# Retention and latent-attention step on one core: squares of c_q one slot earlier, and a section's first product after seven row blocks of h

## The chip, the cores and the metric

The kernel runs on one core of one Trainium2 chip. The metric is the device time of one execution in microseconds (us). The kernel before was timed three times: 2451.93, 2450.89 and 2444.51 us, a median of 2450.89 us.

## The reference

One decoder layer is computed for a prompt of 2048 rows and for 8 decoding sequences of 8 rows (64 "sample" rows). One wide projection feeds two branches, whose outputs are gated, merged and projected back.

```python
h = rms_norm(x, norm_g)
z = h @ w_in
q_r, k_r, v_r, g_r, c_q, c_kv, k_pe, g_m, mg_r, mg_m = jnp.split(z, _in_split_points(), axis=-1)
...
ret_o, ret_state = ret_mixer(q_r, k_r, v_r)
ret_o = head_rms(ret_o).reshape(B, S, RET_WIDTH).astype(x.dtype) * jax.nn.silu(g_r)
...
c_q = rms_norm(c_q, q_norm_g)
q = (c_q @ w_uq).reshape(B, S, MLA_HEADS, MLA_NOPE + MLA_ROPE)
...
c_kv = rms_norm(c_kv, kv_norm_g)
```

Everything is float32. The kernel splits each operand of a product into a high and a low part and adds three products (hi·hi, hi·lo, lo·hi), so every operand needs a "low part" instruction, `low = x - hi`, ahead of the product that reads it. c_q has 384 columns; its norm needs the sum of their squares, which is what the change moves.

## The kernel before

The changed code lies in `front`, the first of the kernel's stages, which fills the span to about 1266 us. It does two things at once ("joint stage").

**The projection.** The rows of h are taken in four sections of 512 (the first also carries the 64 sample rows). For each section the 42 column tiles of `w_in` are multiplied in turn: TensorE (PE) runs 8 row blocks of the 1024-long inner dimension by three products each. A column tile takes two *slots* `g`; there are 84 slots to a section. The weights of a column tile are loaded to `w_raw`, rounded to `w_hi` by ScalarE (ACT, L623), and `w_lo` is made by VectorE (DVE, L865); PE waits for `w_lo` before the tile's first product. Finished banks are copied out (L881, or L885 with a gate), stored by SyncE's DMA queue (SP) to the DRAM tensor `zT`, and read back later.

**The tiles.** Behind the projection run 17 tiles of rows (16 of 128 prompt rows, four to a section, and one of the 64 sample rows), numbered here by prompt tile 0 to 15. Each tile does its work in steps `k`, one per slot, from k = -8 (loads) to k = 11. The next tile of a section begins ten slots later, so steps k = 7, 8 of the *older* tile stand in the same slots as k = -3, -2 of the next. Every engine has a function `tile(e, k)`; in a slot the older tile's step is written first. The sample tile's steps begin at the end of section 0: its k = -2 is slot 0 of section 1, its k = -3 the last slot (83) of section 0.

The steps that matter here:

- k = -4: SP loads the columns c_q, c_kv, v (to `zt`, L395 and L396) and `kp` (L397); GpSimd (POOL) multiplies q and k by the decay (L542).
- older tile, k = 7: POOL makes the low part of the state (`m_s_split`, L569); DVE makes `vs` (L888).
- older tile, k = 8, the *gating*: PE turns the normed output (L1245), DVE multiplies it by the gate (`m_zg`, L1004), ACT rounds it, POOL makes its low part (`m_a_lo<-m_zg`, L572).
- k = -2: POOL squares c_q (`csq`, L546), then makes the low part of q and k (`m_qk`, L548); DVE sums the squares over the three column blocks (`csr`, L910).
- k = -1: POOL makes the low part of c_q (`cg_lo`, L551).
- k = 0: PE turns v (L1159), waits for `csr`, turns c_kv (L1164) and sums `csr` by a product (L1166).
- k = 1: PE waits for `cg_lo` and multiplies c_q by `w_uq` (`m_uq_hi,m_cg_hi` in the trace).

All instructions of an engine run in the order in which they are written, and a wait holds what stands behind it.

**The change of section.** While PE ends a section's last column tile it also turns the next 512 rows of x in eight row blocks (`turn`, L1099). For each block ACT writes `h_hi` (L615) and DVE `h_lo` (L858). The blocks alternate between two banks: from the third on, `turn` waits for the `h_lo` two blocks before. DVE's eight `h_lo` are written at the end of slot 83, behind `tile` of that slot. The section's first product writes into the bank that the row blocks 0, 2, 4 and 6 used, and waits for `h_lo` of all eight.

Of the kernel before, what the change touches and what calls it, by code (L numbers as in the profile page):

```python
# [26 lines left out]
NKT = D_MODEL // P  # L27
# [82 lines left out]
def front(nc, T):  # L110
# [32 lines left out]
    def width(e):  # L143

        return NS if e == SAMPLE else P
# [12 lines left out]
    with ExitStack() as ctx:  # L158
# [89 lines left out]
        def done(eng, name, e):  # L248

            n = e + 1 - (name in only_prompt and e >= SAMPLE)  # L250
            if name in by_pair:
                n = n // 2
            if n > 0:
                eng.wait_ge(S[name], n)
# [259 lines left out]
        @block.gpsimd  # L514
        def _(g_):
            g_.memset(half[:], -0.5).then_inc(halves, 1)
            g_.memset(ones[:], 1.0).then_inc(memset, 1)
            g_.memset(all_ones[:], 1.0).then_inc(memset, 1)
            g_.memset(st[:], 0.0).then_inc(memset, 1)
            for x in (st_hi, st_lo):  # L520
                g_.memset(x[:].bitcast(F32), 0.0).then_inc(memset, 1)

            def power(s):
                g_.wait_ge(halves, 1)
                g_.wait_ge(mean, s + 1)
                if s == 0:
                    g_.tensor_tensor(rstd_x[0:NS, PER:PER + 1], ms[0:NS, PER:PER + 1], half[0:NS, 0:1], ALU.pow)
                else:
                    g_.wait_ge(scaled, PER * s + 1)
                g_.tensor_tensor(rstd_x[:, 0:PER], ms[:, 0:PER], half[:, 0:PER], ALU.pow).then_inc(rs, 1)  # L530

            def tile(e, k):
                w, sample = width(e), e == SAMPLE
                zqk, zcq = zt[:, 0:2 * RH, 0:w], zt[:, CQ:CK, 0:w]
                if k == -5:
                    g_.wait_ge(zin_qk, 96 * (e + 1))
                    g_.tensor_tensor(zs[:, :, 0:w], zs[:, :, 0:w], over_heads(sin[:, 0:w], 2 * RH), ALU.mult).then_inc(S["rots"], 1)  # L537
                elif k == -4:
                    done(g_, "rota", e)
                    if e == 0:  # L540
                        g_.wait_ge(consts, 128)
                    g_.tensor_tensor(zqk, zqk, decay_s[:] if sample else decay[:], ALU.mult).then_inc(S["rotd"], 1)  # L542
                elif k == -2:
                    g_.wait_ge(zin_c, 48 * (e + 1))
                    done(g_, "csr", e - 1)
                    g_.tensor_tensor(csq[:, :, 0:w], zcq, zcq, ALU.mult).then_inc(S["csq"], 1)  # L546
                    done(g_, "qkh", e)
                    g_.tensor_tensor(qk_lo[:, :, 0:w], zqk, qk_hi[:, :, 0:w].bitcast(F32), ALU.subtract).then_inc(S["qkl"], 1)  # L548
                elif k == -1:
                    done(g_, "cgh", e)  # L550
                    g_.tensor_tensor(cg_lo[:, :, 0:w], zcq, cg_hi[:, :, 0:w].bitcast(F32), ALU.subtract).then_inc(S["cgl"], 1)  # L551
                elif k == 0:
                    done(g_, "stats", e)
                    done(g_, "qe", e - 1)
                    done(g_, "cn", e - 1)
                    g_.tensor_tensor(rstd[0:w], stat[0:w], half[0:w, 0:2], ALU.pow).then_inc(S["cr"], 1)
                elif k == 2 and not sample:
                    done(g_, "a1", e)
                    g_.tensor_tensor(am[:], am[:], over_heads(keep[:], RH), ALU.mult).then_inc(S["amk"], 1)
                elif k == (2 if sample else 3):  # L560
                    done(g_, "ah", e)
                    g_.tensor_tensor(a_lo[0:w, :, 0:w], am[0:w, :, 0:w], a_hi[0:w, :, 0:w].bitcast(F32), ALU.subtract).then_inc(S["al"], 1)
                elif k == (26 if sample else 6):
                    done(g_, "hm", e)
                    done(g_, "on", e - 1)
                    g_.tensor_tensor(hr[0:w], hm[0:w], half[0:w, 0:RH], ALU.pow).then_inc(S["hr"], 1)
                elif k == 7 and not sample:
                    done(g_, "sh", e)
                    g_.tensor_tensor(st_lo[:], st[:], st_hi[:].bitcast(F32), ALU.subtract).then_inc(S["sl"], 1)  # L569
                elif k == (29 if sample else 8):  # L570
                    done(g_, "roh", e)
                    g_.tensor_tensor(ro_lo[:, :, 0:w], zg[:, :, 0:w], ro_hi[:, :, 0:w].bitcast(F32), ALU.subtract).then_inc(S["rol"], 1)  # L572
                if sample:
                    if k >= 6 and k % 2 == 0 and (k - 6) // 2 < UNITS:
                        masked_values((k - 6) // 2)

            def masked_values(j):

                h, u = divmod(j, 2)
                if j == 0:  # L580
                    done(g_, "vl", SAMPLE)
                    g_.wait_ge(st_v, 16 * SAMPLE)
                g_.wait_ge(s_up, j)
                rows = bc(row_of[:, 4 * u:4 * u + 4].rearrange("p (a b) -> p a b", b=1), NS, 4, RD)
                for out, src, by in ((vm_hi, v_hi, vm_h), (vm_lo, v_lo, vm_l)):
                    g_.tensor_tensor(out, bc(src[0:NS, h:h + 1].bitcast(F32), NS, 4, RD), rows, ALU.mult).then_inc(by, 1)

            power(0)
            for g in range(LAST):
                s = norm_slot(g, 3)  # L590
                if s is not None:
                    power(s)
                each_tile(g, tile)
                if g == LQ + 8:
                    done(g_, "o", LQ_TILE - 1)
                    for x in (v_hi, v_lo):
                        g_.memset(x[:].bitcast(F32), 0.0).then_inc(lq_nil, 1)
# [235 lines left out]
        def _(v):  # L833
# [62 lines left out]
            def tile(e, k):  # L896
# [6 lines left out]
                elif k == -4:  # L903
                    done(v, "rots", e)
                    done(v, "rotc", e)
                    v.tensor_tensor(zqk, zqk, zs[:, :, 0:w], ALU.add).then_inc(S["rota"], 1)
                elif k == -2:
                    done(v, "csq", e)
                    done(v, "kv", e - 1)
                    v.tensor_reduce(csr[:, 0:w], csq[:, :, 0:w].rearrange("p c t -> p t c"), AX.X, ALU.add).then_inc(S["csr"], 1)  # L910
# [140 lines left out]
            for g in range(LAST):  # L1051
                s, r = divmod(g, SLOTS)
# [6 lines left out]
                k = piece_at(g, 3)  # L1059
# [28 lines left out]
        def _(p):  # L1088
# [13 lines left out]
            def project(g):  # L1102
                s, r = divmod(g, SLOTS)
                if s >= SEC:
                    return
                c, h = divmod(r, 2)
# [6 lines left out]
                    p.wait_ge(w_los, i + 1)  # L1113
                if h == 0 or s == 0:
                    if s and c == 0:
                        p.wait_ge(h_los, NKT * (s + 1) + NKT)
                    else:
                        evicted(p, q - 3)
                for k in range(NKT) if s == 0 else range(4 * h, 4 * h + 4):
                    if g == 0:  # L1120
                        p.wait_ge(h_los, k + 1)
                    elif g == 1:
                        p.wait_ge(h_los, NKT + k + 1)
# [1355 lines left out]
```

## Time and profile before

| | |
|---|---|
| median of 3 runs | 2450.89 us (2444.51 to 2451.93) |
| profiled execution | 2450.32 us, of which the span is 2448.5 us |
| PE busy in the span | 2341.3 us, 96% |
| DVE, ACT, POOL busy | 57%, 46%, 27% |
| clock granted to PE, mean over the span | 0.98 of full |
| the stage `front` | to about 1266 us |

Shares are means over stages with different limits. PE is busy nearly all the time, so a microsecond is won or lost only where PE stands still or runs at the lower of its two clocks; of the other engines it matters only when they are late for PE.

### The profile page before, as it was taken

To read this page: it belongs to the slowest core of one execution; us is meant where nothing else is said; L and a number is where in the kernel's file an instruction comes from. 1 tells how busy PE (TensorE), PEld (TensorE's weight loads), DVE (VectorE), ACT (ScalarE), POOL (GpSimd) and SP (SyncE) were. 2 spreads that over 40 slices of the span, in tenths; PEclk is the share of its full clock that TensorE was granted. 3 is DMA by queue.
4 is the path that set the end of the run, shared out by engine and by line. 5 is a ranking of instruction groups with operands and counts; after the bars stand their busy time and mean duration, and the time that the engine had idled before them with its cause. 6 is when DMAs were issued, how large, how long until landed. Compare 5 with 4: busy or idle time off the path is not lost. (4 is left out here: it accounts for less than half of the span.)

```text
span 2448.5 us, 41028 instructions
## 1 busy us (share of the span) xinstructions
PE 2341.3 (96%) x14354; PEld 2074.9 (85%) x14354; DVE 1401.3 (57%) x2567; ACT 1115.3 (46%) x2367; POOL 657.6 (27%) x548
## 2 busy tenths in 40 slices
PE   6999999999999998999979999799999998999998
PEld 6999988788778887878868988699998897789897
DVE  4445544455434555345538999588888885333342
ACT  3234442245422454124437877388888884111111
POOL 0023412144301342013414766441000021323222
PEclk9999999999999999999989999799999999999999
DMA  7677876789677886567745445244444323655661
GB/s 208 197 207 213 225 204 199 218 221 244 196 233 209 217 253 197 171 183 193 212 147 208 152 143 162 66 126 124 105 107 102 87 72 90 192 169 155 170 182 53
DMA packets 487694, 417.13 MB, mean 170 GB/s; under 512 B 56129, under 2 KB 438850, under 8 KB 480322
## 3 DMA queue, kind: packets, MB, share of 16 engines
q1 hardware_dynamic: 294354, 305.70, 43.4%
q10 hardware_dynamic: 191408, 102.51, 15.8%
q0 software_dynamic: 1728, 6.29, 0.8%
q8 instruction: 116, 1.90, 0.3%
q14 instruction: 88, 0.72, 0.1%
HBM read 307.65 MB, written 144.49 MB: 185 GB/s over the span
## 5 line engine op out<-in xcount | busy, mean ns | idle before, releaser
L65 PE MATMUL a_bank<-a_h_hi,a_w_hi 128*128 128x512 f32 (+1 forms) x1640 | 593.9, 362 | 8.6 <-DVE a_h_lo L858 5.0
L67 PE MATMUL a_bank<-a_h_hi,a_w_lo 128*128 128x512 f32 (+1 forms) x1640 | 581.3, 354 | 0.0
L66 PE MATMUL a_bank<-a_h_lo,a_w_hi 128*128 128x512 f32 (+1 forms) x1640 | 580.8, 354 | 0.0
L65 PEld LDWEIGHTS a_bank<-a_h_hi,a_w_hi 128*128 128x128 f32 x1640 | 310.2, 189 | 51.9 <-issue 9.1
L67 PEld LDWEIGHTS a_bank<-a_h_hi,a_w_lo 128*128 128x128 f32 x1640 | 310.1, 189 | 41.1
L66 PEld LDWEIGHTS a_bank<-a_h_lo,a_w_hi 128*128 128x128 f32 x1640 | 311.0, 190 | 35.4
L623 ACT ACTIVATE a_w_hi<-a_w_raw 128x1024 fp32r<-128x1024 f32 x168 | 174.8, 1040 | 327.9 <-PE a_bank L67 317.4
L865 DVE TENSOR_TENSOR a_w_lo<-a_w_raw,a_w_hi 128x1024 fp32r<-128x1024 f32 x164 | 226.4, 1380 | 92.7 <-ACT a_w_hi L623 92.5
L2000 DVE TENSOR_TENSOR t_pt<-t_bank,t_pt 128x512 fp32r<-128x512 f32 (+3 forms) x320 | 188.8, 606 | 32.3 <-ACT t_pt L1938 28.4
L1952 ACT ACTIVATE t_prob<-t_bank,t_nm 128x512 f32<-128x512 f32 (+3 forms) x320 | 195.9, 624 | 15.4 <-DVE t_nm L2020 12.6
L1938 ACT ACTIVATE t_pt<-t_bank 128x512 fp32r<-128x512 f32 (+3 forms) x320 | 162.8, 539 | 33.2 <-PE t_bank L2097 27.6
L1475 POOL TENSOR_TENSOR p_nat<-p_lat,p_nat 128x1024 fp32r<-128x1024 f32 x64 | 152.7, 2389 | 62.9 <-DVE p_nat L1588 35.4
L2097 PE MATMUL t_bank<-k_ident,t_prob 128*128 128x128 f32 x1088 | 162.6, 275 | 3.4 <-DVE t_pt L2000 1.9
L881 DVE COPY a_zo<-a_bank 128x512 f32<-128x512 f32 (+1 forms) x85 | 50.8, 598 | 200.6 <-PE a_bank L67 200.6
L537 POOL TENSOR_TENSOR m_zs<-m_zs,m_sin 128x1024 f32<-128x1024 f32 (+1 forms) x17 | 41.4, 2435 | 412.6 <-DMA m_cs<-in_cs_pe 412.6
L2097 PEld LDWEIGHTS t_bank<-k_ident,t_prob 128*128 128x128 f32 x1088 | 126.8, 141 | 16.1 <-issue 7.0
L2015 DVE TENSOR_REDUCE t_mx<-t_bank 128x1 f32<-128x512 f32 x192 | 131.4, 684 | 11.7 <-PE t_bank L67 10.0
L2351 DVE TENSOR_TENSOR y_mm<-y_bank,y_mg 128x512 f32<-128x512 f32 (+1 forms) x64 | 44.8, 707 | 100.7 <-POOL y_m_lo L2290 45.9
L2309 ACT ACTIVATE y_m_hi<-y_mm 128x256 fp32r<-128x256 f32 (+1 forms) x64 | 27.2, 425 | 154.2 <-POOL y_mm L2288 154.2
L1739 PE MATMUL p_bank<-p_nat,p_pt 128*128 128x256 f32 x528 | 83.7, 302 | 5.5 <-POOL p_nat L1475 5.5
L1903 POOL DMA_DIRECT2D k_raw<-in_w_out x4 | 2.3, 580 | 317.8 <-PE t_bank L2112 316.1
L2112 PE MATMUL t_bank<-t_pt,k_vt 128*128 128x256 f32 x544 | 84.4, 291 | 1.0 <-DVE t_ot L2025 1.0
(386 smaller groups left out, 5358.3 us busy)
## 6 DMA issues: line engine op xcount, KB each, us to landing
a_w_raw<-in_w_in ACTq DMA_DIRECT2D x162, 512.0 KB, 4.9
between_zT<-a_zo SPq DMA_DIRECT2D x164, 256.0 KB, 2.4
between_LAT<-in_lat_pool SPq DMA_DIRECT2D x256, 128.0 KB, 2.9
p_lat<-between_LAT SPq DMA_DIRECT2D x64, 512.0 KB, 3.2
y_mg<-between_zT SPq DMA_DIRECT2D x112, 128.0 KB, 2.4
a_x<-in_x_prompt SPq DMA_DIRECT2D x16, 512.0 KB, 6.2
m_zt<-between_zT SPq DMA_DIRECT2D x16, 512.0 KB, 4.7
m_zs<-between_zT SPq DMA_DIRECT2D x32, 256.0 KB, 6.5
```

Source lines behind the costliest of these rows:

```text
L65: pe.matmul(out, lh, rh, start=start, stop=False)
L66: pe.matmul(out, lh, rl, start=False, stop=False)
L67: return pe.matmul(out, ll, rh, start=False, stop=stop)
L623: a.activation(w_hi[:, i % 2, :, 0:m], w_raw[:, i % 2, :, 0:m], ACT.Copy).then_inc(w_his, 1)
L865: v.tensor_tensor(low, w_raw[:, i % 2, :, 0:m], w_hi[:, i % 2, :, 0:m].bitcast(F32), ALU.subtract).then_inc(w_los, 1)
L1475: g.tensor_tensor(nat[t % 3][1][0:rows, 0:n], src, nat[t % 3][0][0:rows, 0:n].bitcast(F32), ALU.subtract).then_inc(S["nl"], 1)
L1938: a.activation(pt[:, c % 4, 0:n, 0], bk[:, 5 + c % 2, 0:n * P].rearrange("p (m q) -> p m q", q=P), ACT.Copy).then_inc(S["hi"], 1)
L1952: a.activation(prob[:, s, j, 0:n], bk[:, j, 0:n], ACT.Exp, bias=nm[:, s, e:e + 1], accum_out=total[:, h, t, first_k // G:first_k // G + 1] ...
L2000: v.tensor_tensor(pt[:, c % 4, 0:n, 1], bk[:, 5 + c % 2, 0:n * P].rearrange("p (m q) -> p m q", q=P), pt[:, c % 4, 0:n, 0].bitcast(F32), A ...
L2015: v.tensor_reduce(mx[:, s, j:j + 1], bk[:, j, 0:n * P], AX.X, ALU.max).then_inc(S["mxs"], 1)
L2097: i = p.transpose(bk[:, 5 + c % 2, m * P:(m + 1) * P], prob[:, g % 2, j, m * P:(m + 1) * P], ident[:])
L2112: i = p.matmul(bk[:, 7, 2 * P * e:2 * P * (e + 1)], vt[u][:, k0 + m], pt[:, c % 4, m].rearrange("p x q -> p (x q)"), start=(k0 + m == 0), ...
```

## The change

`csq` on POOL and `csr` on DVE move from step k = -2 to step k = -3, for all 17 tiles. And the first product of sections 1 to 3 waits for seven `h_lo`; the wait for the eighth moves to the eighth row block of that product. Nothing is added or removed.

```diff
@@ gpsimd tile
-                elif k == -2:
+                elif k == -3:
                     g_.wait_ge(zin_c, 48 * (e + 1))
                     done(g_, "csr", e - 1)
                     g_.tensor_tensor(csq[:, :, 0:w], zcq, zcq, ALU.mult).then_inc(S["csq"], 1)
+                elif k == -2:
                     done(g_, "qkh", e)
                     g_.tensor_tensor(qk_lo[:, :, 0:w], zqk, qk_hi[:, :, 0:w].bitcast(F32), ALU.subtract).then_inc(S["qkl"], 1)
@@ vector tile
-                elif k == -2:
+                elif k == -3:
                     done(v, "csq", e)
                     done(v, "kv", e - 1)
                     v.tensor_reduce(csr[:, 0:w], csq[:, :, 0:w].rearrange("p c t -> p t c"), AX.X, ALU.add).then_inc(S["csr"], 1)
@@ tensor project
                     if s and c == 0:
-                        p.wait_ge(h_los, NKT * (s + 1) + NKT)
+                        p.wait_ge(h_los, NKT * (s + 1) + NKT - 1)
                     else:
                         evicted(p, q - 3)
                 for k in range(NKT) if s == 0 else range(4 * h, 4 * h + 4):
+                    if s and c == 0 and k == NKT - 1:
+                        p.wait_ge(h_los, NKT * (s + 1) + NKT)
                     if g == 0:
```

Three places show what stands where now. First, POOL around prompt tile 5, the second of its section. Before, from the decay of k = -4 on:

```order
L542 TENSOR_TENSOR m_zt<-m_zt,m_decay 128x1024
L569 TENSOR_TENSOR m_s_split<-m_s,m_s_split 128x512
L572 TENSOR_TENSOR m_a_lo<-m_zg,m_a_hi 128x512
L546 TENSOR_TENSOR m_csq<-m_zt 128x384
L548 TENSOR_TENSOR m_qk<-m_zt,m_qk 128x1024
L551 TENSOR_TENSOR m_cg_lo<-m_zt,m_cg_hi 128x384
```

Now:

```order
L542 TENSOR_TENSOR m_zt<-m_zt,m_decay 128x1024
L570 TENSOR_TENSOR m_s_split<-m_s,m_s_split 128x512
L546 TENSOR_TENSOR m_csq<-m_zt 128x384
L573 TENSOR_TENSOR m_a_lo<-m_zg,m_a_hi 128x512
L549 TENSOR_TENSOR m_qk<-m_zt,m_qk 128x1024
L552 TENSOR_TENSOR m_cg_lo<-m_zt,m_cg_hi 128x384
```

The squares stand in front of the older tile's gating; `m_qk` and `cg_lo` still stand behind it. Second, DVE at the same tile, from the older tile's `vs` on. Before:

```order
L888 TENSOR_TENSOR m_vs<-a_bank,m_vs 128x8x64
L865 TENSOR_TENSOR a_w_lo<-a_w_raw,a_w_hi 128x1024
L885 TENSOR_TENSOR a_zo<-a_bank,a_sg 128x512
L1004 TENSOR_TENSOR m_zg<-a_bank,m_zg 128x512
L910 TENSOR_REDUCE m_csr<-m_csq 128x128
L865 TENSOR_TENSOR a_w_lo<-a_w_raw,a_w_hi 128x1024
```

Now:

```order
L889 TENSOR_TENSOR m_vs<-a_bank,m_vs 128x8x64
L911 TENSOR_REDUCE m_csr<-m_csq 128x128
L866 TENSOR_TENSOR a_w_lo<-a_w_raw,a_w_hi 128x1024
L886 TENSOR_TENSOR a_zo<-a_bank,a_sg 128x512
L1005 TENSOR_TENSOR m_zg<-a_bank,m_zg 128x512
L866 TENSOR_TENSOR a_w_lo<-a_w_raw,a_w_hi 128x1024
```

The sum has moved in front of one `w_lo`, one copy out and the gating. Third, DVE at the change from section 0 to section 1, where the sum is that of the sample tile (128x64). Before:

```order
L865 TENSOR_TENSOR a_w_lo<-a_w_raw,a_w_hi 128x1024
L906 TENSOR_TENSOR m_zt<-m_zt,m_zs 128x8x64
L858 SCALAR_TENSOR_TENSOR a_h_lo<-a_bank,a_gain,a_h_hi 128x512 x8
L865 TENSOR_TENSOR a_w_lo<-a_w_raw,a_w_hi 128x1024
L910 TENSOR_REDUCE m_csr<-m_csq 128x64
```

Now:

```order
L866 TENSOR_TENSOR a_w_lo<-a_w_raw,a_w_hi 128x1024
L907 TENSOR_TENSOR m_zt<-m_zt,m_zs 128x8x64
L911 TENSOR_REDUCE m_csr<-m_csq 128x64
L859 SCALAR_TENSOR_TENSOR a_h_lo<-a_bank,a_gain,a_h_hi 128x512 x8
L866 TENSOR_TENSOR a_w_lo<-a_w_raw,a_w_hi 128x1024
```

There the sum has moved in front of all eight `h_lo` of the new section.

## Rows read from the trace of the kernel before

**Rows 1.** The page's first part: busy us, share of the span, instructions of each engine.

```profile
PE 2341.3 (96%) x14354; PEld 2074.9 (85%) x14354; DVE 1401.3 (57%) x2567; ACT 1115.3 (46%) x2367; POOL 657.6 (27%) x548
```

**Rows 2.** PE's waits, 100 to 1250 us: us in total, times, longest.

```profile
PE a_bank L1164 <- DVE m_csr L910: 12.9, 7, 3.2
PE a_bank L65 <- DVE a_h_lo L858: 5.0, 3, 1.7
...
PE a_bank L65 <- DVE a_w_lo L865: 3.7, 7, 0.5
```

**Rows 3.** Timeline of PE, tiles 5 and 7: start, us, instruction, [idle before <-releaser].

```profile
542.28 0.44 PE L1164 MATMUL a_bank<-a_ident,m_zt 128*128 128x128 f32 x2 [1.18 <-DVE m_csr L910]
...
545.94 0.44 PE L65 MATMUL a_bank<-m_uq_hi,m_cg_hi 128*128 128x384 f32 x1
...
627.55 0.44 PE L1164 MATMUL a_bank<-a_ident,m_zt 128*128 128x128 f32 x2 [3.21 <-DVE m_csr L910]
```

**Rows 4.** Timeline of DVE at tile 5.

```profile
536.35 1.22 DVE L865 TENSOR_TENSOR a_w_lo<-a_w_raw,a_w_hi 128x1024 fp32r<-128x1024 f32 x1 [1.92 <-ACT a_w_hi L623]
...
541.64 0.59 DVE L910 TENSOR_REDUCE m_csr<-m_csq 128x128 f32<-128x384 f32 x1 [2.86 <-POOL m_csq L546]
542.15 2.86 DVE L865 TENSOR_TENSOR a_w_lo<-a_w_raw,a_w_hi 128x1024 fp32r<-128x1024 f32 x1
```

**Rows 5.** Timeline of POOL at tile 5.

```profile
534.23 1.31 POOL L569 TENSOR_TENSOR m_s_split<-m_s,m_s_split 128x512 fp32r<-128x512 f32 x1
539.51 1.30 POOL L572 TENSOR_TENSOR m_a_lo<-m_zg,m_a_hi 128x512 fp32r<-128x512 f32 x1 [3.98 <-ACT m_a_hi L655]
540.78 0.82 POOL L546 TENSOR_TENSOR m_csq<-m_zt 128x384 f32<-128x384 f32 x1
541.57 2.36 POOL L548 TENSOR_TENSOR m_qk<-m_zt,m_qk 128x1024 fp32r<-128x1024 f32 x1
543.89 2.00 POOL L551 TENSOR_TENSOR m_cg_lo<-m_zt,m_cg_hi 128x384 fp32r<-128x384 f32 x1
```

**Rows 6.** Timelines of DVE, POOL, SP and PE, change to section 1.

```profile
343.42 1.41 DVE L858 SCALAR_TENSOR_TENSOR a_h_lo<-a_bank,a_gain,a_h_hi 128x512 fp32r<-128x512 f32 x2 [2.63 <-ACT a_h_hi L615]
...
350.28 1.59 DVE L858 SCALAR_TENSOR_TENSOR a_h_lo<-a_bank,a_gain,a_h_hi 128x512 fp32r<-128x512 f32 x2 [0.69 <-ACT a_h_hi L615]
...
353.20 0.37 DVE L910 TENSOR_REDUCE m_csr<-m_csq 128x64 f32<-128x192 f32 x1
...
350.37 0.51 POOL L546 TENSOR_TENSOR m_csq<-m_zt 128x192 f32<-128x192 f32 x1 [8.21 <-DMA m_kp<-between_zT]
...
345.64 2.21 SPq L397 DMA_DIRECT2D m_kp<-between_zT  x1
...
344.32 0.63 PE L1099 MATMUL a_bank<-a_ident,a_x 128*128 128x128 f32 x4 [0.91 <-DVE a_h_lo L858]
...
352.01 0.47 PE L65 MATMUL a_bank<-a_h_hi,a_w_hi 128*128 128x512 f32 x1 [1.66 <-DVE a_h_lo L858]
```

**Rows 7.** Timelines of POOL, DVE and PE at tiles 4 and 8.

```profile
496.01 1.80 POOL L546 TENSOR_TENSOR m_csq<-m_zt 128x384 f32<-128x384 f32 x1 [2.19 <-DMA m_kp<-between_zT]
...
497.91 0.39 PE L65 MATMUL a_bank<-a_h_hi,a_w_hi 128*128 128x512 f32 x1
...
792.54 0.83 POOL L546 TENSOR_TENSOR m_csq<-m_zt 128x384 f32<-128x384 f32 x1 [2.05 <-DMA m_kp<-between_zT]
793.33 3.41 POOL L548 TENSOR_TENSOR m_qk<-m_zt,m_qk 128x1024 fp32r<-128x1024 f32 x1
...
792.57 1.88 DVE L865 TENSOR_TENSOR a_w_lo<-a_w_raw,a_w_hi 128x1024 fp32r<-128x1024 f32 x1 [4.55 <-ACT a_w_hi L623]
...
794.59 0.42 PE L65 MATMUL a_bank<-a_h_hi,a_w_hi 128*128 128x512 f32 x1
```

**Rows 8.** Windows: busy us of each engine, PE's granted clock, DMA share, GB/s.

```profile
628.00:633.00 5.00, 5.00 (x17) 4.01 (x18) 3.94 (x9) 0.47 (x2) 3.79 (x3) 0.66 0.73 209
352.00:358.00 6.00, 5.99 (x19) 4.80 (x20) 1.51 (x2) 0.69 (x3) 0.70 (x2) 0.72 0.72 198
```

## The prediction

> **What bounds the kernel now.** I read the page first: PE is busy 96% of the span [rows 1], so only PE's standstills and its lower clock can be won back. Then the list of what PE waited for while `front` runs. Three lines of it touch the change [rows 2]: `csr`, 12.9 us in seven waits; `h_lo` of the section starts, 5.0 us in three; and `w_lo`, 3.7 us in seven waits of up to 0.5 us. The last says that at those tiles `w_lo` has no slack at all: whatever is put in front of it on DVE, PE waits for. Then the timelines of DVE, POOL, SP and PE around three kinds of place: a tile with an older tile ahead of it (tile 5), the change of section, and the first tile of a section (tiles 4 and 8). The tempting sum is 12.9 us plus what the section starts give, some 15 us. The timelines say that it isn't to be had.
>
> **Tiles behind an older tile.** At tile 5 POOL is free of `m_s_split` at 535.54, then waits for the gating until 539.51, and only then squares c_q [rows 5]; DVE stands 2.86 us for it [rows 4], PE 1.18 us [rows 3]. With the squares ahead of the gating they run at 535.5 to 536.4, in POOL's idle time, at no cost; the c columns were there long before. The sum then starts at 536.4 and holds DVE for 0.51 us (541.64 to 542.15, rows 4), so `w_lo` starts at 536.9 instead of 536.35 and PE, which has no slack there, loses 0.55 us. The copy out and the gating behind it are as late, so POOL's low part of the gating starts at 540.05 instead of 539.51 and ends at 541.35. PE's wait at L1164 is gone.
>
> What is late next is `cg_lo`. It stands behind the gating and `m_qk` in POOL's order, as before, and between `m_qk` and `cg_lo` comes one `w_lo` of DVE: `m_qk` ends at 543.93, `w_lo`, started at 542.15, takes 2.86 us instead of the 1.22 us of the earlier one and ends at 545.01, and `cg_lo` takes 2.00 us, until 545.89 [rows 4, 5]. PE starts c_q's product at 545.94 [rows 3], right on its end. So before, PE's wait for `csr` only hid that `cg_lo` was due. Without it PE comes 0.8 us sooner and waits for `cg_lo` instead. `m_qk` now starts at 541.35 rather than 541.57 (0.55 us later gating, 0.8 us of squares out of the way), so `cg_lo` ends 0.2 us sooner, and that is all that PE gains: 0.2 us, not 1.18. At tile 7 the wait of 3.21 us [rows 3] moves in the same way, since the gating is in front of `cg_lo` there too. Of the seven waits of rows 2 all are at second or fourth tiles of a section, where the older tile has the same steps; I give each of the eight such tiles 0.2 us: **-1.6 us**. The bounds are 0 and the 12.9 us of rows 2. I take the lower end, because `cg_lo` ends 0.05 us before its user. The third tiles have no wait for `csr`, and nothing to win.
>
> **The section starts.** The last two `h_lo` take 1.59 us together, until 351.87, and PE starts at 352.01 [rows 6]. With one fewer to wait for PE starts about 0.8 us sooner; the eighth is needed 21 products later and is hidden. The bank of the product is free, since blocks 0, 2, 4 and 6 are done. Three starts: **-2.4 us** (bounds 0 and the 5.0 us of rows 2).
>
> **The sample tile at the change to section 1.** Here the move meets something that the other tiles don't have. The sum now stands in front of the eight `h_lo` [third place of the order]. It waits for the squares, and these wait for the columns: SP issues `kp` only at 345.64, behind a row of stores, and POOL squares at 350.37, after an idle of 8.21 us that this transfer ended [rows 6]. Before, nobody minded: DVE did the `h_lo` from 343.42 and summed at 353.20. Now DVE waits for squares that end at 350.88, sums for 0.37 us, and begins its first `h_lo` at about 351.3 instead of 343.42. PE can't go on, because from the third block on `turn` needs an `h_lo` (344.32 in rows 6), and the two banks hold two blocks. ACT's third `h_hi` waits for PE in turn. The whole chain of eight blocks, which takes until 352.01, starts 7.9 us later: **+7.9 us**. Nothing covers it: there are no other products to issue. The transfer doesn't move, as SP's queue is busy with its own stores and not waiting for DVE. The bounds are 0 (if the columns came before 342.9) and about 9 us (if they came 1 us later).
>
> **First tiles.** At tile 4 the squares wait for `kp` until 496.01 and at tile 8 until 792.54 [rows 7]. There DVE now waits in front of `w_lo`, and POOL goes from the squares straight to `m_qk`. At tile 8 before, `w_lo` was issued at 792.57, waited for the squares to end at 793.37, ran until 794.45, and `m_qk` was held until then: 3.41 us instead of 2.36 [rows 5, 7]. The two engines' instructions take turns, each some 1.1 us and 2.4 us long. Now `m_qk` comes first, at 793.3 to 795.7; `w_lo`, ready at 793.9 behind the sum, runs from 795.7 to 796.8, and PE, which started on it at 794.59, loses 2.2 us. At tile 4: squares until 496.84, `m_qk` until 499.2, `w_lo` until 500.3, PE's start was at 497.91: 2.4 us. Together **+4.6 us**. Their bounds: 1.1 us together if `w_lo` runs beside `m_qk`, 4.6 if not; rows 7 show not. Tiles 0 and 12 lose nothing in the same count: tile 0's `w_lo` ends behind `m_qk` as it did, and at tile 12 the columns are early enough.
>
> The Trainium skill, "SBUF — State Buffer", section "SBUF: two separate sides", says the same more sharply: VectorE with two SBUF operands and GpSimd take one port pair as a lock, for a whole instruction, whoever starts first, so being early on POOL is no gift to DVE. By it these 4.6 us stand; if the two could overlap, they would shrink to 1.1.
>
> **PE's clock.** After the 3.21 us wait of tile 7 PE runs with 0.66 of the clock in a stretch of 5 us, and after the section start with 0.72 in 6 us [rows 8]: 1.7 us each. The new standstill at the section change is longer than both and I charge it one such spell more; of the new ones at tiles 4 and 8 (2.4 and 2.2 us, shorter than 3.21) one in two; of the spells at tiles 7 and 11, whose wait shrinks to some 2.7 us, one in two goes; and of those at the other two section starts one. Net 0, within 3.4 us either way.
>
> **Sum.** -1.6 - 2.4 + 7.9 + 4.6 + 0 = +8.5 us on the profiled execution's 2450.32 us (span 2448.5 and 1.8 around it): **2458.8 us**. That is 7.9 us over the median of 2450.89, or 0.32%, just past the 0.3% (7.4 us) that a measurement of this kernel can tell from no change.
>
> **Rivals.**
> *The columns come in time.* If with the changed order the transfers of tiles 4, 8 and sample land before DVE reaches the sum (for the sample tile before 342.9, 7.4 us sooner than now), 12.5 us of the sum fall away: 2446.3 us, not slower. Against it: the idle of POOL ends with `kp` in all three rows, and none of SP's work is taken away.
> *POOL and DVE overlap.* If `w_lo` runs beside `m_qk`, tiles 4 and 8 cost 1.1 us, and `cg_lo` ends 1.1 us sooner, so that the eight tiles give about 0.8 us each more: 2458.8 - 3.5 - 6.4 = 2448.9 us, the same as before. Against it stand the lengths 2.86, 1.88 and 3.41.
> *The standstill costs more than its length.* If PE restarts at 1.2 GHz, turning the blocks becomes PE's own limit and tiles 4 and 8 each bring a spell: two to three spells more, 2458.8 + 1.7 x 3 = 2463.9 us. For it: the standstill is nearly three times as long as the wait of tile 7 that brought one. The Trainium skill, "TensorE: Matmul & The Clock Gate", section "HAM oscillation — how this bites in real kernels", warns of this: each wait between stretches of products is paid again in a slow start. Rows 8 agree behind waits of 3.21 and 1.66 us.
> *The change doesn't do what it says* at the section starts, the eighth block being waited for all the same: 2458.8 + 2.4 = 2461.2 us, which the forecast's own range holds.
>
> **How the numbers follow.** My forecast gets 0.74, the late restart 0.13, the columns in time 0.07, the overlap 0.06. The forecast itself lies at 2458.8 within some 4 us, from the clock's 3.4 and a microsecond of transfer: 2455 to 2463; about six in ten of that is beyond 0.3%. Slower: 0.74 x 0.6 + 0.13 = 0.57; same: 0.74 x 0.4 + half of the columns' case + the overlap = 0.39; faster: 0.04. For eight in ten the range goes from 2449, which takes in the overlap, to 2465.
>
> **What would show it.** Right: in PE's waits L1164 is gone and c_q's product waits for `cg_lo` some 0.6 us at tile 5 and 2.7 at tile 7; L1099 waits some 8.8 us once, at 344 us; L65 waits for `w_lo` some 2.3 us at tiles 4 and 8, and about 1.1 instead of 0.5 at tile 5; `h_lo` waits are 0.8 us. Wrong: `csr` of the sample tile ends before 344 us; `cg_lo` is done when PE comes; or PE's lower clock takes more than 5 us off or on.

## The result, and the profile after

The changed kernel takes 2455.61 us (median of 20 runs), the kernel before beside it 2451.65 us (20 runs): a ratio of 1.0018, with a 95% interval of 1.0010 to 1.0026. So it is slower by 4 us, which lies within the 0.3%. I had forecast 2458.8 us, slower by 0.32%: the direction is right, and the time lies in the stated range of 2449 to 2465, but the measured change is half of the forecast one. A time more than 0.3% slower, which I had called the likeliest (0.57), did not come. (One run of the changed kernel took 7949.65 us; it is left out of the ratio.) The profiled execution took 2457.95 us, its span 2456.2 us, 7.6 us more than the profiled execution before, so the two profiles show more than the medians. That gap is taken up below.

What PE waited for while `front` ran, of the changed kernel, from 100 to 1275 us (total, times, longest), against [rows 2]:

```profile
PE a_bank L1100 <- DVE a_h_lo L859: 12.6, 6, 9.0
PE a_bank L65 <- DVE a_w_lo L866: 11.5, 9, 2.6
PE a_bank L65 <- POOL m_cg_lo L552: 8.1, 6, 2.5
PE a_bank L65 <- DVE a_h_lo L859: 1.3, 3, 0.5
PE a_bank L65 <- DVE m_qt_lo L1010: 0.2, 1, 0.2
PE a_bank L65 <- DVE a_zo L886: 0.2, 1, 0.2
```

The waits for `csr`, 12.9 us before, are gone as announced. In their place PE waits 8.1 us for `cg_lo`; `w_lo` has gone from 3.7 to 11.5, and `turn` shows 12.6 us, of which one wait is 9.0. For `turn` the same list of before has

```profile
PE a_bank L1099 <- DVE a_h_lo L858: 4.7, 8, 0.9
```

Together the waits are 33.9 us instead of 26.3. PE's timeline shows where:

```profile
352.75 1.08 PE L1100 MATMUL a_bank<-a_ident,a_x 128*128 128x128 f32 x4 [9.01 <-DVE a_h_lo L859]
...
360.92 0.47 PE L65 MATMUL a_bank<-a_h_hi,a_w_hi 128*128 128x512 f32 x1 [0.23 <-DVE a_h_lo L859]
...
506.98 0.50 PE L65 MATMUL a_bank<-a_h_hi,a_w_hi 128*128 128x512 f32 x1 [2.61 <-DVE a_w_lo L866]
...
548.94 0.50 PE L65 MATMUL a_bank<-a_h_hi,a_w_hi 128*128 128x512 f32 x1 [1.04 <-DVE a_w_lo L866]
...
556.46 0.44 PE L65 MATMUL a_bank<-m_uq_hi,m_cg_hi 128*128 128x384 f32 x1 [0.49 <-POOL m_cg_lo L552]
...
641.42 0.69 PE L65 MATMUL a_bank<-m_uq_hi,m_cg_hi 128*128 128x384 f32 x1 [2.48 <-POOL m_cg_lo L552]
...
689.65 0.47 PE L65 MATMUL a_bank<-a_h_hi,a_w_hi 128*128 128x512 f32 x1 [0.52 <-DVE a_h_lo L859]
...
804.64 0.50 PE L65 MATMUL a_bank<-a_h_hi,a_w_hi 128*128 128x512 f32 x1 [2.19 <-DVE a_w_lo L866]
```

The 9.01 us are the change to section 1, 2.61 and 2.19 us the first tiles 4 and 8, 1.04 us the `w_lo` of tile 5, 0.49 and 2.48 us `cg_lo` at tiles 5 and 7. The section starts (360.92, 689.65) wait 0.2 to 0.5 us instead of 1.66. DVE, POOL and SP at the change of section, beside [rows 6]:

```profile
351.57 0.37 DVE L911 TENSOR_REDUCE m_csr<-m_csq 128x64 f32<-128x192 f32 x1 [10.45 <-POOL m_csq L546]
351.86 1.40 DVE L859 SCALAR_TENSOR_TENSOR a_h_lo<-a_bank,a_gain,a_h_hi 128x512 fp32r<-128x512 f32 x2
...
351.03 0.51 POOL L546 TENSOR_TENSOR m_csq<-m_zt 128x192 f32<-128x192 f32 x1 [8.55 <-DMA m_kp<-between_zT]
...
346.78 1.73 SPq L397 DMA_DIRECT2D m_kp<-between_zT  x1
```

It is read from below: SP issues `kp` at 346.78, its landing lets POOL square at 351.03, DVE has stood 10.45 us for the sum, and only then writes its first `h_lo`. DVE and POOL at tile 5, beside [rows 4, 5]:

```profile
547.15 0.60 DVE L911 TENSOR_REDUCE m_csr<-m_csq 128x128 f32<-128x384 f32 x1 [1.93 <-POOL m_csq L546]
547.66 1.22 DVE L866 TENSOR_TENSOR a_w_lo<-a_w_raw,a_w_hi 128x1024 fp32r<-128x1024 f32 x1
...
552.15 3.39 DVE L866 TENSOR_TENSOR a_w_lo<-a_w_raw,a_w_hi 128x1024 fp32r<-128x1024 f32 x1 [2.07 <-ACT a_w_hi L624]
...
546.28 0.84 POOL L546 TENSOR_TENSOR m_csq<-m_zt 128x384 f32<-128x384 f32 x1
550.83 1.29 POOL L573 TENSOR_TENSOR m_a_lo<-m_zg,m_a_hi 128x512 fp32r<-128x512 f32 x1 [3.71 <-ACT m_a_hi L656]
552.08 2.38 POOL L549 TENSOR_TENSOR m_qk<-m_zt,m_qk 128x1024 fp32r<-128x1024 f32 x1
554.42 1.98 POOL L552 TENSOR_TENSOR m_cg_lo<-m_zt,m_cg_hi 128x384 fp32r<-128x384 f32 x1
```

The squares run in POOL's idle time, but `m_qk` and `cg_lo` still come behind the gating, with a `w_lo` of DVE between them: it is issued at 552.15, ends 1.1 us after `m_qk`, and `cg_lo` ends at 556.40. PE starts at 556.46.

### The profile page after: what moved, and what is told of

Read it like the earlier page. It is cut to its first block and busy times, and to the rows that moved or that the text cites. A ratio compares the mean times of both kernels' runs of the same rounds, so it can differ in the third digit from the quotient of the medians.

```text
span 2456.2 us, 41028 instructions
## 1 busy us (share of the span) xinstructions
PE 2342.5 (95%) x14354; PEld 2078.1 (85%) x14354; DVE 1402.9 (57%) x2567; ACT 1114.8 (45%) x2367; POOL 652.6 (27%) x548
## 5 line engine op out<-in xcount | busy, mean ns | idle before, releaser
L65 PE MATMUL a_bank<-a_h_hi,a_w_hi 128*128 128x512 f32 (+1 forms) x1640 | 592.1, 361 | 13.0 <-DVE a_w_lo L866 11.5
L65 PEld LDWEIGHTS a_bank<-a_h_hi,a_w_hi 128*128 128x128 f32 x1640 | 309.3, 189 | 56.2 <-DVE a_w_lo L866 16.1
L866 DVE TENSOR_TENSOR a_w_lo<-a_w_raw,a_w_hi 128x1024 fp32r<-128x1024 f32 x164 | 233.3, 1422 | 86.8 <-ACT a_w_hi L624 86.7
L1941 ACT ACTIVATE t_pt<-t_bank 128x512 fp32r<-128x512 f32 (+3 forms) x320 | 162.5, 538 | 32.9 <-PE t_bank L2100 27.1
L2100 PEld LDWEIGHTS t_bank<-k_ident,t_prob 128*128 128x128 f32 x1088 | 126.8, 141 | 15.4 <-issue 6.8
L1582 DVE TENSOR_TENSOR p_lt<-p_bank,p_lt 128x512 fp32r<-128x512 f32 x144 | 83.7, 619 | 1.5 <-ACT p_lt L1507 1.3
```

The lines of the kernel that those rows point to most:

```text
L65: pe.matmul(out, lh, rh, start=start, stop=False)
L866: v.tensor_tensor(low, w_raw[:, i % 2, :, 0:m], w_hi[:, i % 2, :, 0:m].bitcast(F32), ALU.subtract).then_inc(w_los, 1)
L1582: v.tensor_tensor(lt[s][1][:, c, 0:w], bk[:, c, 0:w], lt[s][0][:, c, 0:w].bitcast(F32), ALU.subtract).then_inc(S["ltl"], 1)
L1941: a.activation(pt[:, c % 4, 0:n, 0], bk[:, 5 + c % 2, 0:n * P].rearrange("p (m q) -> p m q", q=P), ACT.Copy).then_inc(S["hi"], 1)
L2100: i = p.transpose(bk[:, 5 + c % 2, m * P:(m + 1) * P], prob[:, g % 2, j, m * P:(m + 1) * P], ident[:])
```

## The experiments

Theory A is the prediction's: four independent prices (tiles behind an older one, section starts, sample tile, first tiles), each made by what stands behind a waiting instruction. The rivals are that one of the prices is nothing, or that the prices don't add up because a wait in one place covers another or the clock gives it back. To weigh the last, this table sets three things of each profiled execution side by side: PE's waits in `front`; what PE lost there to its lower clock (the sum of 1 minus the granted clock over windows of 1 us, from 100 us to the last product of c_q; a *spell* below is a stretch at the half clock that costs 1.7 us); and the time from the first product of c_q to the last. The medians of before beside them were 2451.23 to 2451.66 us.

| kernel | median us (runs) | ratio, 95% interval | waits | lost to clock | first to last |
|---|---|---|---|---|---|
| before | 2451.65 (20) | | 26.3 | 11.9 | 1065.5 |
| changed | 2455.61 (20) | 1.0018 (1.0010 to 1.0026) | 33.9 | 11.9 | 1071.3 |
| section starts alone | 2444.32 (12) | 0.9974 (0.9962 to 0.9985) | 23.1 | 6.8 | 1057.4 |
| sample tile alone | 2460.10 (8) | 1.0040 (1.0026 to 1.0053) | 34.5 | 13.7 | 1072.3 |
| first tiles alone | 2454.85 (12) | 1.0013 (1.0003 to 1.0023) | 30.1 | 15.4 | 1072.7 |
| changed, all eight `h_lo` | 2457.44 (12) | 1.0021 (1.0008 to 1.0035) | 35.6 | 10.2 | 1070.7 |
| changed, sample tile back | 2448.82 (12) | 0.9985 (0.9972 to 0.9998) | 27.1 | 3.4 | 1059.3 |
| changed, only behind an older tile | 2440.34 (6) | 0.9952 (0.9933 to 0.9971) | 21.4 | 5.1 | 1054.3 |
| changed, sums back | 2432.73 (5) | 0.9925 (0.9912 to 0.9938) | 17.6 | 3.4 | 1048.8 |
| that, `cg_lo` early | 2425.04 (5) | 0.9894 (0.9874 to 0.9913) | 12.8 | 0 | 1039.7 |

Take waits and clock from the last column and 1024 to 1029 us are left in every row. Part of that spread is counting twice: in the three rows with the 9 us wait, 2.4 to 3.8 us of the clock's loss lie in time in which PE stood anyway, and are in both columns. Counted once, 1027 to 1029 us are left. So to about 1 us to either side these two are what the executions differ by in `front`. Each row is one execution; the clock's part differs between executions of the same kernel (see "Both kernels again").

**Section starts alone.** The kernel before with the third part of the diff only.

```diff
-                        p.wait_ge(h_los, NKT * (s + 1) + NKT)
+                        p.wait_ge(h_los, NKT * (s + 1) + NKT - 1)
...
+                    if s and c == 0 and k == NKT - 1:
+                        p.wait_ge(h_los, NKT * (s + 1) + NKT)
```

> The kernel before with the section's first product waiting for seven row blocks alone; squares and sum stay at k = -2. Theory A (the two edits are independent, and this one saves PE what the profile after shows, 1.66 to about 0.5 us at each of three starts): about 3 us less than before, 2448 to 2449, ratio near 0.9987; the waits of L1164 for the sum stay at 12.9 us. Rival B (the earlier start only moves the wait to the eighth block or to the next weights, or the gain in the changed kernel came from the late section start): no change, ratio 1.000, and h waits of L65 at 5 us or a new wait inside the product.

It is faster by 0.26%, some 6 us, and not 3. The waits fell by 3.1 us, as theory A has it (PE's `a_h_lo` at L65: 1.9 us in three). The rest of the difference between the two profiled executions is the clock. Windows of 6 us behind its three section starts:

```profile
352.00:358.00 6.00, 5.06 (x24) 4.11 (x25) 3.01 (x4) 2.94 (x5) 2.35 (x3) 1.00 0.51 149
677.00:683.00 6.00, 5.48 (x25) 4.52 (x25) 2.44 (x3) 2.12 (x3) 0.00 (x0) 1.00 0.55 162
974.00:980.00 6.00, 6.00 (x28) 4.99 (x27) 1.92 (x2) 1.06 (x1) 0.00 (x0) 1.00 0.69 224
```

All three show a granted clock of 1.00 (third from the right); behind the first start it was 0.72 before [rows 8]. In that execution of before, each of the three waits of 1.66 us had a spell of 1.7 us on top; here, with waits of 0.5 to 0.8 us, none has.

**Sample tile alone, and sample tile back.** Once the kernel before with only the sample tile's square and sum at k = -3, once the changed kernel with only them back at k = -2 (on DVE; the same on POOL).

```diff
-                elif k == -2:
+                elif k == (-3 if sample else -2):
                     done(v, "csq", e)
```

```diff
-                elif k == -3:
+                elif k == (-3 if not sample else -2):
                     done(v, "csq", e)
```

> The kernel before with square and sum moved to k = -3 for the sample tile alone. Theory A: the whole 7 to 9 us of loss by itself, 2459 to 2460, ratio 1.003, with one wait of some 9 us of the row blocks for h_lo near 344 us and PE at half clock behind it. Rival B (a hold there is caught up later, since transfers and stores go on in the meantime): within 2 us of before.

> The changed kernel with square and sum of the sample tile alone back at k = -2, behind the eight h_lo of section 1. Theory A (the sum, held by the late columns, holds h_lo and with it PE, some 8 us): the 9.0 us wait of the row blocks at 352 us goes back to 0.9, and the time falls by about 7 us against the changed kernel, to 2448 to 2449, some 0.1% under the kernel before. Rival B (the loss comes from the other sixteen tiles, squares that run at another time beside VectorE's work): the time stays within 2 us of the changed kernel's 2455.6.

The first is 0.40% slower than before, the second 6.8 us faster than the changed kernel. Of the first, from the list of PE's waits:

```profile
PE a_bank L1101 <- DVE a_h_lo L860: 12.3, 7, 9.0
```

The 9.0 us stand there with nothing else of the change, and with the sample tile back they are gone from the changed kernel (4.7 us in eight, none over 0.9). This price is settled, and theory A has it right.

**First tiles alone.** The kernel before with square and sum at k = -3 for tiles 0, 4, 8 and 12.

```diff
-                elif k == -2:
+                elif k == (-3 if not sample and prompt(e) % PER == 0 else -2):
                     done(v, "csq", e)
```

> The kernel before with square and sum moved to k = -3 at the first tile of each section alone (tiles 0, 4, 8, 12). Theory A: w_lo waits of 2.2 to 2.6 us at tiles 4 and 8 and none new at 0 and 12; 4.6 to 8 us over before, 2456 to 2459, the upper end if each wait brings a stretch at half clock. Rival B (the two engines' work overlaps and only the wait for the squares counts): 1 us over before, ratio under 1.001.

Slower by 0.13%, 3.6 us in the medians and less than expected. POOL and DVE at tile 4 there:

```profile
493.94 0.83 POOL L547 TENSOR_TENSOR m_csq<-m_zt 128x384 f32<-128x384 f32 x1 [1.98 <-DMA m_kp<-between_zT]
494.73 2.38 POOL L550 TENSOR_TENSOR m_qk<-m_zt,m_qk 128x1024 fp32r<-128x1024 f32 x1
...
494.80 0.60 DVE L912 TENSOR_REDUCE m_csr<-m_csq 128x128 f32<-128x384 f32 x1 [5.33 <-POOL m_csq L547]
495.32 2.86 DVE L867 TENSOR_TENSOR a_w_lo<-a_w_raw,a_w_hi 128x1024 fp32r<-128x1024 f32 x1
```

`m_qk` begins at 494.73 and ends at 497.11; `w_lo`, issued at 495.32, ends at 498.18, some 1.1 us later, and PE waits 2.0 us for it. The wait at tile 8 is 1.9 us. Theory A's mechanism holds; the price is 3.9 us of waits.

**Only behind an older tile.** The changed kernel with square and sum of the sample tile and of the first tiles back at k = -2.

```diff
-                elif k == -3:
+                elif k == (-3 if (not sample and prompt(e) % PER) else -2):
                     done(v, "csq", e)
```

> The changed kernel with square and sum moved only at the twelve tiles that have an older tile ahead; the first tile of each section and the sample tile keep k = -2. Theory A (the first tiles cost 4.6 us because the squares, held by late columns, let the low part of q and k take the port before w_lo): 4 to 7 us under the run with the sample tile alone put back (2448.8), 2442 to 2445, and no w_lo wait above 1.1 us. Rival B (these 2.2 to 2.6 us waits would be waited for elsewhere): within 2 us of 2448.8.

0.48% faster than before, and 8.5 us below the kernel with only the sample tile back, more than the 4 to 7 us that theory A expected. Between these two profiled executions the waits for `w_lo` fell from 11.3 to 6.7 us, the 4.6 us of tiles 4 and 8, and the time from first to last by 5.0 us; the rest of the 8.5 is not explained by them. Beside the section starts alone (0.26% faster) the twelve tiles bring some 0.2%: the waits are 1.7 us shorter (23.1 to 21.4) and the clock's loss about as much (6.8 to 5.1).

**All eight `h_lo`.** The changed kernel without its third part, the other half of the first experiment.

```diff
-                        p.wait_ge(h_los, NKT * (s + 1) + NKT - 1)
+                        p.wait_ge(h_los, NKT * (s + 1) + NKT)
...
-                    if s and c == 0 and k == NKT - 1:
-                        p.wait_ge(h_los, NKT * (s + 1) + NKT)
```

> The changed kernel without the edit at the section starts: the first product waits for all eight h_lo again, square and sum at k = -3. Theory A (the two edits add): the changed kernel's 2455.6 plus the 6.4 us that the section edit alone gave, 2460 to 2462, ratio 1.004; waits of L65 for h_lo back at 1.66 us at two starts at least, with half clock behind them. Rival B (the section edit gives nothing beside the held section start, so the whole loss is the squares' and was 4 us all along): 2455 to 2457.

2457.44 us: below theory A's 2460 to 2462 and closer to the rival's 2455 to 2457. The wait for `h_lo` at the starts is back at 5.0 us in three, but the kernel is only 1.8 us slower than the changed one by the medians, where the section starts alone had brought 7.3. The half clock that theory A wanted behind the starts is missing too: all three waited 1.65 to 1.66 us, and the granted clock behind them stayed at 1.00. Windows behind the starts of sections 2 and 3:

```profile
687.00:693.00 6.00, 5.83 (x26) 4.86 (x27) 1.33 (x3) 0.69 (x3) 0.00 (x0) 1.00 0.69 207
983.00:989.00 6.00, 5.22 (x23) 4.35 (x24) 1.86 (x2) 1.28 (x2) 0.00 (x0) 1.00 0.66 203
```

So in the changed order the edit at the starts had no spells to save in this execution, only waits. The four parts taken alone, -0.26, +0.40, +0.13 and -0.22% (the last is the experiment before less the section starts), make +0.05%, against +0.18% for the whole; with an interval of 0.1 to 0.2% to either side of each this decides nothing, and that the parts add up to the microsecond isn't shown.

**Sums back.** The changed kernel with the sum on DVE back at k = -2 for all tiles, the squares on POOL still at k = -3.

```diff
@@ vector tile
-                elif k == -3:
+                elif k == -2:
                     done(v, "csq", e)
```

> The changed kernel with the sum (VectorE) back at k = -2 for all tiles; the squares (GpSimd) stay at k = -3, in front of the older tile's gating. Theory A (what costs is the sum's place on VectorE, in front of w_lo, gating and h_lo; what caps the gain is cg_lo behind the gating): no wait for the sum at L1164, w_lo waits back to some 0.5 us, no long wait at 352 us; PE still waits for cg_lo, about 0.5 us at tile 5 and 2 us at tile 7; each second and fourth tile gains about 0.8 us and the section starts 3: some 9 us under before, 2442 to 2443, ratio 0.996. Rival B (the squares on GpSimd at their new time take VectorE's port and cost as much as they save): no better than 2449, ratio 0.999 or more, with w_lo waits above 1 us at the second and fourth tiles.

0.75% faster than before, and faster than theory A expected, since only 3.4 us are lost to the clock. PE's waits in it:

```profile
PE a_bank L65 <- POOL m_cg_lo L553: 6.8, 6, 2.1
PE a_bank L1101 <- DVE a_h_lo L860: 4.7, 8, 0.9
PE a_bank L65 <- DVE a_w_lo L867: 3.6, 7, 0.5
PE a_bank L65 <- DVE a_h_lo L860: 1.9, 3, 0.8
PE a_bank L1168 <- DVE m_csr L912: 0.6, 2, 0.3
```

So beside the section starts, the gain came with the move on POOL and the cost with the move on DVE: with the sum where it was, neither `h_lo` nor `w_lo` stands behind a wait for the columns, and PE waits only 0.6 us for `csr`.

**`cg_lo` early.** That kernel with `cg_hi` (ACT) and `cg_lo` (POOL) of the twelve tiles behind an older one in front of the older tile's gating too, at its k = 8. If `cg_lo` is what really limited these tiles, its 6.8 us go.

```diff
@@ gpsimd tile (low_cg holds the lines of k == -1; has_older: any prompt tile but a section's first)
+                if k == 8 and not sample and has_older(e + 1):
+                    low_cg(e + 1)
...
-                elif k == -1:
-                    done(g_, "cgh", e)
-                    g_.tensor_tensor(cg_lo[:, :, 0:w], zcq, cg_hi[:, :, 0:w].bitcast(F32), ALU.subtract).then_inc(S["cgl"], 1)
+                elif k == -1 and not has_older(e):
+                    low_cg(e)
```

> The kernel with the squares alone moved (2432.7), and at the twelve tiles behind an older one also the high and the low part of c_q, which now stand in front of the older tile's gating on ScalarE and GpSimd. Theory A (cg_lo behind the gating is what PE waits for once the sum is there in time; with it early nothing is late there): the 6.8 us of waits for cg_lo are gone and the time is 5 to 7 us less, 2426 to 2428, ratio 0.990. Rival B (the next thing in the chain is as late: the weights' low part, held by GpSimd's earlier work, or the gating): within 2 us of 2432.7, the waits named anew.

2425.04 us, 1.06% faster than before: the fastest of all, and 7.7 us under the experiment before it. Its waits in `front`, and POOL at tile 5:

```profile
PE a_bank L1117 <- DVE a_h_lo L876: 4.7, 8, 0.9
PE a_bank L65 <- DVE a_w_lo L883: 4.0, 8, 0.5
PE a_bank L1184 <- DVE m_csr L928: 2.2, 3, 1.0
PE a_bank L65 <- DVE a_h_lo L876: 1.9, 3, 0.8
```

```profile
529.73 1.16 POOL L539 TENSOR_TENSOR m_cg_lo<-m_zt,m_cg_hi 128x384 fp32r<-128x384 f32 x1 [0.96 <-ACT m_cg_hi L667]
531.97 1.29 POOL L584 TENSOR_TENSOR m_a_lo<-m_zg,m_a_hi 128x512 fp32r<-128x512 f32 x1 [1.08 <-ACT m_a_hi L667]
533.21 3.40 POOL L561 TENSOR_TENSOR m_qk<-m_zt,m_qk 128x1024 fp32r<-128x1024 f32 x1
```

No wait for `cg_lo` is left; of its 6.8 us, 2.0 come back as waits for `csr` and `w_lo`, so the waits are 4.8 us shorter. None is above 1.0 us, and from 100 us to the last product of c_q PE runs at its full clock throughout. Of the 25.8 us that its stretch from first to last product is shorter than before, 13.5 are waits and 11.9 are clock.

**Both kernels again.** Two more profiled executions of each, unchanged, to see what repeats.

> The kernel before once more, unchanged. Its profiled execution was 1.3 us below the median of 20 and that of the change 2.3 us above it, which is half of the 7.6 us between the two profiles. Theory A: PE's waits in front repeat within 0.3 us in total (26.3 us), and what differs between two executions is in how much time PE runs at its lower clock (11.9 us lost in front in the first profile, 8 to 16 here), with most stretches at the same places, right behind PE's waits. Rival: PE's waits themselves scatter by 2 to 4 us from one execution to the next.

> As the other repetition of the kernel before: theory A has 26.3 us of waits in front again and the lower clock's share moving; the rival has waits that scatter by 2 to 4 us.

> The changed kernel once more, unchanged. Theory A: PE's waits in front repeat (33.9 us within 0.3), 7.6 us more than before, and the median lies only 4 us higher because on the mean PE loses less time to its lower clock in front than before, since the section starts no longer bring a stretch: 6 to 12 us lost here. Rival: the waits scatter by 2 to 4 us, and the 4 us of the medians are simply the mean of them.

> As the other repetition of the changed kernel: theory A has 33.9 us of waits in front again and 6 to 12 us lost to the lower clock; the rival has waits that scatter by 2 to 4 us.

Waits: 26.3, 26.4 and 30.0 us before, 33.9, 32.8 and 32.5 us now. Lost to the clock: 11.9, 11.9 and 11.9 us before, 11.9, 8.5 and 6.8 us now. Medians of eight runs: 2451.17 and 2452.01 us before, 2453.41 and 2451.32 us now. Theory A had waits that repeat within 0.3 us and a clock that moves. Of the changed kernel this holds to within 1.4 us. Of the kernel before, the third execution has a wait of 2.9 us for `w_lo` (below) and one of 1.0 us for `qt_lo` that the first has not, which is the rival's scatter; and its clock's loss, which theory A let go from 8 to 16 us, was the same each time, though not at the same places. Windows of the first profiled execution of the changed kernel:

```profile
347.00:359.00 12.00, 6.25 (x32) 6.20 (x32) 3.94 (x6) 2.62 (x4) 1.73 (x2) 0.57 0.42 117
508.00:512.00 4.00, 4.00 (x15) 3.17 (x13) 1.83 (x2) 1.38 (x2) 1.01 (x1) 0.57 0.94 261
641.00:645.00 4.00, 3.58 (x13) 3.48 (x14) 1.19 (x8) 0.00 (x0) 1.02 (x2) 0.57 0.92 267
805.00:809.00 4.00, 4.00 (x12) 3.14 (x11) 2.01 (x3) 1.95 (x3) 1.01 (x1) 0.57 0.81 228
```

and of its third:

```profile
347.00:359.00 12.00, 6.50 (x32) 6.36 (x32) 3.94 (x6) 2.74 (x4) 1.73 (x2) 0.57 0.37 103
508.00:512.00 4.00, 4.00 (x23) 3.23 (x22) 3.27 (x10) 1.25 (x4) 0.70 (x1) 1.00 0.88 251
641.00:645.00 4.00, 4.00 (x21) 3.55 (x21) 1.98 (x6) 3.01 (x5) 0.00 (x0) 1.00 0.52 153
805.00:809.00 4.00, 4.00 (x24) 3.57 (x22) 1.09 (x8) 0.00 (x0) 0.70 (x1) 1.00 0.88 257
```

The stretch behind the 9 us standstill is in all three executions (ten of its twelve microseconds at the half clock, some five of them while PE stood). Those behind the waits of tiles 4, 7 and 8 are in the first alone, though the third waits there nearly as long (2.03, 2.48 and 2.01 us).

## Why the prediction had the direction and too large a size

- **Tiles behind an older one**, forecast -1.6 us: measured -1.7 (12.9 us of `csr` gone, 8.1 us of `cg_lo` new, and the six waits for `w_lo` some 0.5 us longer each, 3.1 us). That eight times 0.2 us comes so close is in part luck: tiles 5, 7, 9, 11 and 13 gave 0.2 us each, but tile 3 gave 0.6, tile 15 0.1 and tile 1, which had no wait for `csr`, nothing. The reading that `cg_lo` is next, 0.05 us behind, was right: 0.49 and 2.48 us were measured where 0.6 and 2.7 were forecast, and with `cg_lo` moved as well its wait was gone. The 0.8 us by which PE was to come sooner is too much by the prediction's own rows, 1.18 less 0.55; but the gain of 0.2 us does not rest on it.
- **Sample tile**, forecast +7.9 us: `turn` waits 7.9 us more (4.7 to 12.6), and its longest wait is 9.0 us where I had named 8.8. It stands with this one part moved, and goes with it.
- **First tiles**, forecast +4.6 us with 2.4 and 2.2 at tiles 4 and 8: measured 2.61 and 2.19 in the first execution, 2.18 and 1.12 in the second, 2.03 and 2.01 in the third. The rule of the Trainium skill ("SBUF — State Buffer", "SBUF: two separate sides"), that the shared port pair is held for a whole instruction, agrees with the trace here: `w_lo` beside `m_qk` took 2.86 us instead of 1.22 and ended 1.1 us behind it. The rival in which the two overlap is out.
- **Section starts**, forecast -2.4 us: mis-sized. The waits fell from 5.0 to 1.3 us in the first profile and to 1.8 and 1.3 in the others, -3.2 to -3.7 us, while the prediction took off 0.8 us at each. With the section starts alone they also fell by 3.1 us, 1.0 us at each; the rest is the first start, which in the changed order has hardly anything to wait for.
- **PE's clock**, forecast "Net 0, within 3.4 us either way": this is the step that failed. In the pair of profiled executions it is indeed 0 (11.9 us each). Over three executions it is -2.9 us on the mean (11.9 before; 11.9, 8.5, 6.8 now). By places, as means of three: behind tiles 7 and 11, where I let 1.7 us go, 4.0 went; at the starts of sections 2 and 3, where I let 1.7 go too, 2.8; the new waits of tiles 4 and 8, charged 1.7, brought 0.6; and the standstill, charged 1.7, brought 4.0. But of the 5.1 us counted behind the standstill 2.3 to 3.0 lie in time in which PE stood, and cost nothing beyond the wait. Without them the clock took 11.6 us from PE's work before and 6.5 us now: -5.1 us on the mean, where the forecast was 0 within 3.4. Why so many spells went is open. At tiles 7 and 11 the wait fell from 3.2 to 2.5 us, and over all profiled executions the shorter one seldom brings a spell (last section). Both starts run without one, as they do with the section starts alone; but with all eight `h_lo` they ran without one too.

Together: waits +6.7 us (the mean of 33.9, 32.8 and 32.5 against the two executions of before without the chance wait) and, with nothing counted twice, clock -5.0 us against the same two, so +1.7 us. The time from the first product of c_q to the last is 2.3 us longer in these executions (0.9 us if the third of before is taken in). The medians differ by 4.0 us, and those of the repetitions by 2.1 and 0.0. So the waits, forecast at +8.5 us, came to +6.7, and most of the rest of the difference is the term that was put at 0. The other part of the gap between the profiles, 7.6 us, and the medians is chance: the execution of before was 1.3 us below its median, that of the change 2.3 us above its own. The rival "the standstill costs more than its length" named the right place: the stretch behind 9 us is there each time, three times as long as the one behind the first section start of before, and the blocks turn slowly (1.08 us instead of 0.63). But over the whole of `front` the two or three spells more that it asked for are not seen. What stays open is whether the whole is 0.09% or 0.18% slower: the repetitions of eight runs gave 1.0014 (0.9999 to 1.0030) and 1.0009 (0.9995 to 1.0022), and those of the unchanged kernel against itself 1.0009 and 0.9999.

## What to carry to other kernels

Moving an instruction ahead is two edits where two engines are involved: here the producer's move into idle time brought the gain, and the consumer's move, which put a wait for a DMA in front of work that PE needs, the loss; try them apart. Before a wait is counted as won, look at how late the next operand of the same engine is: here it came 0.05 us before its user, and the wait changed its name. And price a wait with the clock behind it, from more than one execution: of the best version's gain in `front` nearly half was clock.

## What the runs showed of the hardware

*Whether a stretch at the half clock follows a wait of 2 us is not fixed.* Counted over every profiled execution, before and changed and the experiments, it came behind the 9 us standstill each time (5 of 5), behind the 3.2 us waits of tiles 7 and 11 each time (12 of 12), behind waits of 2.5 us at the same tiles in 3 cases of 12, behind section starts with 1.66 us in 10 of 18 (seven of nine in the three executions of the kernel before), and behind section starts with 0.5 to 0.8 us in none of 22. The length of the wait alone doesn't order them: 1.66 us brought it more often than 2.5; but at a section start several shorter waits of `turn` stand ahead of the one of 1.66 us. What else decides wasn't tried. The Trainium skill ("TensorE: Matmul & The Clock Gate", "HAM oscillation — how this bites in real kernels") tells of a kernel that pays a slow start again behind each of its waits of some 3 to 5 us; the runs agree for the long standstill and the waits of 3.2 us, and only in part for the shorter ones.

*A stretch at the half clock also came without a wait.* In the kernel before, one of 6.8 us begins at 390.0 us (3.4 of the 11.9 us lost), though PE had not waited since 352 us; just before, it had run products of 64 and 8 columns for 3 us. In the three executions of the changed kernel one begins at 397.9 to 399.1 us, less than 2 us behind the same products, with no wait of PE since 361 us. The two repetitions of the kernel before have none there. So not all of the clock's loss stands behind a wait; whether these products bring it wasn't tried.

*About a microsecond between two operands decides which engine goes first.* In [rows 7] POOL's squares at tile 4 began at 496.01 us, 0.12 us behind DVE's `w_lo` (issued at 495.89), and PE did not wait. In the third execution of the kernel before the squares began at 497.09, 1.03 us ahead of `w_lo`, and POOL and DVE met the other way round:

```profile
497.88 2.35 POOL L548 TENSOR_TENSOR m_qk<-m_zt,m_qk 128x1024 fp32r<-128x1024 f32 x1
...
498.12 3.18 DVE L865 TENSOR_TENSOR a_w_lo<-a_w_raw,a_w_hi 128x1024 fp32r<-128x1024 f32 x1 [4.55 <-ACT a_w_hi L623]
```

`m_qk` began 0.24 us before `w_lo` was issued, `w_lo` ended 1.1 us behind it, and PE waited 2.9 us, as in the changed kernel. That the columns stood earlier against `w_lo` made this place slower.

*A sum was not held up.* `csr` was issued beside a running `m_qk` (494.73 and 494.80 at tile 4 of the experiment with the first tiles alone) and took 0.60 us, as long as at tile 5 of the changed kernel, where POOL stood idle meanwhile (547.15). `w_lo`, which reads two operands from SBUF where the sum reads one, took 2.86 us beside the same `m_qk`.
